# Decode scores taken earlier: sixteen page pairs in the first eight slots of a head group

## The chip, the cores and the metric

One core of a Trainium2 chip runs the whole kernel. The metric is the time of one execution on the device in microseconds (us), the median over runs.

## The reference

One layer of a hybrid decoder is computed for a prompt of 1024 tokens and for 8 sequences that decode one token each against 4096 cached tokens. An adaLN modulation and an RMSNorm give `h`, one projection gives eight parts, and two branches follow:

```python
hc, bc, cc, gc, q, k, v, ga = jnp.split(h @ w_in, ...)
conv_y = conv3(cc * hc)
ya = _rmsnorm(bc * conv_y, g_conv) * jax.nn.silu(gc)
z = q.k / sqrt(64) + b_sb                                 # per head
log_keep = where(mask, log_sigmoid(-z), 0)
a = where(mask, exp(log_sigmoid(z) + sum of log_keep between s and t), 0)
yb = _rmsnorm(a @ v, g_attn) * jax.nn.silu(ga)
y = x + gate * _rmsnorm(concat(ya, yb) @ w_out, g_post)
```

For the decode rows `k` and `v` are 32 pages of 128 tokens for each sequence, gathered from a pool by a page table. All values are float32.

## The kernel before

The program has five instruction streams that meet only in semaphores: TensorE (PE), VectorE (DVE), ScalarE (ACT), GpSimd (POOL) and SyncE (SP), whose queue issues most DMAs. After a start (loads, modulation, transposes) the work is done in four **head groups** of two heads and 128 channels each. Then comes the output projection with the residual.

A group is written as a loop over 32 **slots** in each stream, with a different body in each; a stream goes through its own slots in order, and the slots of different streams are tied by waits alone. In slots 0 to 7 PE does products of the input projection and of the values. From slot 8 on, the prompt's attention runs in 24 **units** (slot = unit + 8), and the products of the input projection (a block scheme with seven products for each pair of parts; `S1`, `S2`, `S4` are sums of weights that POOL makes in `weight_sum`) fill PE in between. One unit is a chain: PE writes scores (`scores`), DVE clamps two units at a time (`clamp`, L1211), ACT does three activations, DVE a scan and a subtraction (`log_weights`, L1225 and L1231), one slot later PE transposes the result (`turn`, L1590), ACT exponentiates, and PE multiplies by the values. In slot t DVE runs `log_weights` of unit t - 9, then (in even slots) `clamp` of units t - 8 and t - 7, then the reductions for the page pairs of slot t - 1. PE's `turn` in slot t is for unit t - 9 as well.

Beside it, each group handles two decode sequences. Their keys come in **pairs** of pages (512 KB): SP loads a pair into one of four buffers (`kring`), POOL multiplies it by the query (L622) into one of two buffers (`prod`), DVE sums each head's products (`reduce_pair`, L1201). Pairs 0 to 15 are one sequence, 16 to 31 the other. `pairs_at(slot)` says which pairs SP, POOL and DVE handle in a slot: two in each of slots 0 to 5 (pairs 0 to 11), then one in each of 6, 7, 8, 9, 11, 12, 13, 15, and so on to 31. A product waits for its keys and for the reduction two pairs before it; a load waits for the product four pairs before it. The pages of values are loaded by the same queue of SP, in an order that is fixed by slot, and used by PE (`value_quad`).

When a sequence's 16 pairs are reduced, its scores go through POOL (`decode_scores`: add the bias), ACT (`decode_logs`: five activations), POOL (`decode_softplus`: one addition), PE (`cumulate`: four matmuls with 256 columns counted as two pairs in the trace), DVE (`decode_log_weights`, in slot 14) and ACT (`decode_a`, in slot 19). For the first sequence of a group these stand in slots 10, 11, 12 and 13 of their streams. In POOL's slots 7 to 10, `weight_sum` steps 0 to 3 make `S1`, `S2`, `S4` and one sum in place for the second pair of parts; step 0 stands ahead of the slot's products of pages, steps 1 to 3 behind them. PE needs them in slots 9, 11, 12 and 13.

In the first group the query rows arrive late, and in DVE's slots 0 and 5 `gates` waits for PE and stands ahead of the next slot's reductions.

Of the kernel before, what the change touches and what calls it, by code (L numbers as in the profile page):

```python
# [58 lines left out]
SLOTS = 32  # L59
ACT_SET = "natural_log_exp_and_others"  # L60
# [36 lines left out]
def first_col(u):  # L97

    return QC - P * UNITS[u][2]


def pairs_at(slot):

    if slot < 6:
        return (2 * slot, 2 * slot + 1)
    late = [s for s in range(6, SLOTS) if s < 10 or s % 2 or s % 4 == 0]
    return (12 + late.index(slot),) if slot in late else ()


def pieces_at(u):  # L110
# [14 lines left out]
def stick_breaking_mixer(nc, x_prompt, x_sample, c_prompt, c_sample, cache_k, cache_v, state_conv,  # L125
# [4 lines left out]
    with ctx:  # L130
# [401 lines left out]
        def _(pool):  # L532
# [20 lines left out]
            def decode_scores(g, k, first):  # L553

                pool.wait_ge(red_done, 32 * g + 16 * (k + 1))
                if not (first and k == 0):
                    pool.wait_ge(d_a, 2 * g + k)
                pool.tensor_tensor(zb[:, :].rearrange("p (h r) -> p h r", h=NH), zd[:, k],
                                   bsb[:, :].unsqueeze(2).to_broadcast([P, NH, PAGES]), ALU.add).then_inc(d_zb, 1)

            def decode_softplus(g, k):

                pool.wait_ge(d_ln, 2 * g + k + 1)
                pool.wait_ge(d_rise, 2 * g + k + 1)
                pool.tensor_tensor(spd[:, :], spd[:, :], zx[:, :], ALU.add).then_inc(d_sp, 1)
# [41 lines left out]
            def body(g, first, last):  # L607
                for t in range(SLOTS):

                    if t == 7:  # L610
                        weight_sum(g, 1, 0)
                    if t == 12:
                        decode_softplus(g, 0)
                    if not first and t in (0, 1):
                        weight_sum(g, 0, 2 + t)
                    for p in pairs_at(t):
                        if p % 16 == 0:
                            pool.wait_ge(q_full[p // 16], 16 * g + 16)
                        pool.wait_ge(k_full[p % 4], 32 * (8 * g + p // 4 + 1))
                        if not (first and p < 2):  # L620
                            pool.wait_ge(red_done, 32 * g + p - 1)
                        pool.tensor_tensor(  # L622
                            prod[:, p % 2].rearrange("p (j c) -> p j c", j=2), kring[:, p % 4],
                            qb[:, p // 16].unsqueeze(1).to_broadcast([P, 2, HALF]), ALU.mult).then_inc(prod_ready, 1)
                    if t == 10:
                        decode_scores(g, 0, first)
                    if t in (8, 9, 10):
                        weight_sum(g, 1, t - 7)
                    if t in (18, 20, 21, 23):
                        weight_sum(g, 2, (18, 20, 21, 23).index(t))  # L630
                    if t in (24, 30):
                        silu_min(g, t // 30)
                    if t == 26:
                        silu_mul(g, 0)
                silu_mul(g, 1)
                decode_scores(g, 1, first)
                if not last:
                    weight_sum(g + 1, 0, 0)
                decode_softplus(g, 1)
                if not last:  # L640
                    weight_sum(g + 1, 0, 1)
# [18 lines left out]
        def _(act):  # L660
            def run(out, in_, func, done, **kw):
                nc.scalar.activation(out, in_, func, **kw).then_inc(done, 1)  # L662
# [192 lines left out]
                run(av[:, u % 3, 0:P * UNITS[u][2]], ps[:, Z + u % 3, 0:P * UNITS[u][2]], ACT.Exp, a_ready)  # L855

            def body(g, first, last):
                for t in range(SLOTS + 1):
                    u = t - 8
                    if 0 <= u < NU:  # L860
                        lo, head = first_col(u), UNITS[u][3]
                        act.wait_ge(zc_ready, NU * g + u + 1)
                        if not (first and u < 2):
                            act.wait_ge(lw_ready, NU * g + u - 1)
                        run(rise[:, u % 2, lo:QC], ps[:, Z + u % 3, 0:QC - lo], ACT.Relu, rise_ready,
                            bias=bsh[:, bass.ds(2 * g + head, 1)])
                        z = sp[:, lo:QC]
                        if not (first and u < 1):
                            act.wait_ge(ln_done, NU * g + u)
                        run(z, zc[:, u % 3, lo:QC], ACT.Exp, exp_done)  # L870
                        act.wait_ge(exp_done, NU * g + u + 1)
                        run(ps[:, Z + u % 3, 0:QC - lo], z, ACT.Ln, ln_done, bias=1.0)
                    if u >= 1:
                        weights(g, u - 1, first)
                    if first and t < 6:
                        evac_qk(g, t)
                    if t == (6 if first else 0):
                        evac_v(g, first, 0)
                    if not first and t < 7:
                        for i, j in ((), ((0, 1), (0, 5)), ((0, 2), (0, 6)), (), ((0, 4), (1, 1), (1, 5)),  # L880
                                     ((1, 2), (1, 6)), ())[t]:
                            evac_st(g, first, last, i, j)
                    if t in (4, 6) and not first:
                        squares(g - 1, t // 6)
                    if t == 7:
                        evac_v(g, first, 1)
                        if not first:
                            evac_st(g, first, last, 1, 4)
                        evac_v(g, first, 2)
                        key_rows_copy(g, 0, first)  # L890
                    if t == 8:
                        key_rows_copy(g, 1, first)
                    if t == 19:
                        out_copy(g)
                    if t >= 8 and t < SLOTS and u % 2 == 1:
                        i = u // 2
                        for back, j in {0: ((-1, 4), (0, 1)), 1: ((0, 5), (0, 2), (0, 6)), 2: ()}[i % 3]:
                            if i or not back:
                                evac_st(g, first, last, 2 + i // 3 + back, j)
                    if first and t in (1, 5):  # L900
                        gate_strips(t // 5)
                    if t == 10:
                        key_rows_copy(g, 2, first)
                    if t in (21, 27):
                        silu_step(g, t // 27, 0)
                    if t in (23, 29):
                        silu_step(g, t // 29, 1)
                        silu_step(g, t // 29, 2)
                    if t in (25, 31):
                        silu_end(g, t // 31)  # L910
                    if t == 11:
                        decode_logs(g, 0)
                    if t == 19:
                        decode_a(g, 0, first)

                evac_st(g, first, last, 5, 4)
                evac_b(g, last, 0)
                decode_logs(g, 1)
                evac_b(g, last, 1)
                evac_b(g, last, 2)  # L920
                decode_a(g, 1, first)
# [7 lines left out]
            for n in range(OUT_UNITS):  # L929
                t, j = divmod(n, 2)  # L930
# [414 lines left out]
        def _(pe):  # L1345
# [77 lines left out]
            def body(g, first, last_):  # L1423
# [227 lines left out]
                for t in range(8, SLOTS + 2):  # L1651
                    u = t - 8
                    if u < NU and u % 2 == 0:
                        scores(u)
                    if u % 2 == 0 and u >= 4:
                        outputs(u - 4)
                    page_values(t)
                    if u < NU:
                        for i, j, ks in pieces_at(u)[0]:
                            product(i, j, ks)  # L1660
                    else:
                        project_b(u - NU, range(0, 4))
                    if 1 <= u <= NU:
                        turn(u - 1)
                    if u == NU:
                        product(5, 4)
                    if u < NU:
                        for i, j, ks in pieces_at(u)[1]:
                            product(i, j, ks)
                    else:  # L1670
                        project_b(u - NU, range(4, KT))
                    if t == 13:
                        cumulate(0)
                    if t in (8, 10):
                        key_rows(t // 2 - 3)
                    if t == 18 and not first:
                        own_heads_T(1)
# [137 lines left out]
```

## Time and profile before

| | |
|---|---|
| median of 3 runs (lowest to highest) | 843.7 us (841.34 to 844.4) |
| the profiled execution, its own time | 843.7 us |
| its span in the trace | 842.0 us |
| mean granted clock of TensorE | 0.987 |
| busy: PE, DVE, POOL, ACT | 94%, 64%, 51%, 41% |
| read from and written to HBM | 185.25 MB, 11.66 MB |

All times in the rows count from the start of the span in us. The groups follow each other at a distance of about 159 us; the unit 4 transposes, for instance, start at 126.56, 283.46, 442.19 and 601.19. In a timeline row stand the start, the length, the engine, the line, the operation, output and inputs, the count, and in brackets how long the engine stood idle before it and what ended that. A row with a count covers several instructions in sequence. A busy share is no measure of distance to the bound by itself: what is to be read is which engine waits in a stretch, and for whom.

### The profile page before, as it was taken

The numbers are of one execution on the slowest core, as the hardware profiler recorded it, in microseconds if no ns is written. First come the engines' busy times: TensorE is split into PE (matmuls) and PEld (weight loads), VectorE is DVE, ScalarE is ACT, GpSimd is POOL, SyncE is SP. The second block draws the span as 40 slices with busy tenths as digits, with TensorE's granted clock in tenths as the row PEclk, the third lists the DMA queues.
The fourth block names the chain that finished last, engine by engine and source line by source line (L and its number), as shares of the span: only waits on it lengthen the run. The fifth ranks groups of instructions, "written<-read, shape, count | busy, mean of one in ns | idle before, by whom it ended". The sixth has DMA issues, their size and how long they took to land. (4 is left out here: it accounts for less than half of the span.)

```text
span 842.0 us, 14505 instructions
## 1 busy us (share of the span) xinstructions
PE 793.6 (94%) x4445; PEld 521.4 (62%) x4445; DVE 540.7 (64%) x739; ACT 349.1 (41%) x722; POOL 429.5 (51%) x230
## 2 busy tenths in 40 slices
PE   0899999999999999999999999999999999999995
PEld 0455776666787676668866766787566664443442
DVE  2576679786585888838759786585788844223334
ACT  6310155775122667811255685122557821121122
POOL 0104896574787577566965475787566620100000
PEclk9989999999999999999999999999999999999998
DMA  8999767577689888776898776879877787564001
GB/s 325 325 328 302 226 224 221 183 233 228 227 257 311 260 257 263 241 240 217 292 290 263 251 236 203 271 234 311 275 222 250 227 281 316 144 207 139 38 26 52
DMA packets 131072, 197.85 MB, mean 235 GB/s; under 512 B 10026, under 2 KB 51031, under 8 KB 130995
## 3 DMA queue, kind: packets, MB, share of 16 engines
q1 hardware_dynamic: 99794, 181.20, 65.6%
q10 hardware_dynamic: 31200, 15.73, 6.6%
q8 instruction: 35, 0.57, 0.3%
q14 instruction: 43, 0.34, 0.1%
HBM read 185.25 MB, written 11.66 MB: 234 GB/s over the span
## 5 line engine op out<-in xcount | busy, mean ns | idle before, releaser
L622 POOL TENSOR_TENSOR prod<-ring,qb 128x1024 f32<-128x1024 f32 x128 | 308.7, 2427 | 199.8 <-DMA ring<-in_cache_k_dram 90.6
L1347 PE MATMUL ps<-hT,wsl 128*128 128x258 f32 (+1 forms) x640 | 174.7, 419 | 0.0
L1201 DVE TENSOR_REDUCE zd<-prod 128x16 f32<-128x1024 f32 x128 | 154.3, 1213 | 26.5 <-POOL prod L622 26.1
L1347 PEld LDWEIGHTS ps<-hT,wsl 128*128 128x128 f32 x640 | 119.3, 191 | 54.1 <-issue 19.8
L1347 PE MATMUL ps<-xT,wS 128*128 128x258 f32 x352 | 92.1, 385 | 0.0
L1347 PE MATMUL ps<-xT,wsl 128*128 128x258 f32 x352 | 89.5, 386 | 1.4 <-DVE gab L1082 0.9
L1211 DVE TENSOR_SCALAR zc<-ps,bsb 128x512 f32<-128x512 f32 (+3 forms) x96 | 54.8, 612 | 46.4 <-PE ps L1347 46.4
L1347 PE MATMUL ps<-ring,apad 128*8 128x512 f32 (+1 forms) x608 | 82.4, 623 | 1.8 <-DMA ring<-in_cache_v_dram 1.5
L662 ACT ACTIVATE rise<-ps,bsh 128x512 f32<-128x512 f32 (+3 forms) x96 | 55.3, 576 | 50.2 <-DVE zc L1211 50.1
L1347 PEld LDWEIGHTS ps<-xT,wsl 128*128 128x128 f32 x352 | 62.9, 190 | 21.3 <-issue 6.0
L1225 DVE TENSOR_TENSOR_SCAN ps<-rise,ps 128x512 f32<-128x512 f32 (+3 forms) x64 | 65.5, 1024 | 13.2 <-ACT ps L662 13.1
L662 ACT ACTIVATE av<-ps 128x512 f32<-128x512 f32 (+3 forms) x96 | 46.6, 486 | 65.0 <-PE ps L1590 63.7
L1347 PEld LDWEIGHTS ps<-xT,wS 128*128 128x128 f32 x352 | 62.1, 190 | 16.2 <-issue 9.5
L1347 PEld LDWEIGHTS ps<-wsl,hT 128*128 128x128 f32 (+1 forms) x576 | 63.5, 181 | 6.2 <-issue 4.9
L1347 PE MATMUL ps<-wsl,hT 128*128 128x128 f32 (+1 forms) x576 | 66.5, 275 | 0.0
L1590 PE MATMUL ps<-ident,zc 128*128 128x128 f32 x288 | 48.1, 276 | 8.3 <-DVE zc L1231 8.3
L1231 DVE TENSOR_TENSOR zc<-zc,ps 128x512 f32<-128x512 f32 (+3 forms) x96 | 52.9, 551 | 2.2
L655 POOL TENSOR_TENSOR rs<-ss,half 128x1 f32<-128x1 f32 x8 | 4.4, 545 | 91.1 <-DVE ss L1329 91.1
L1590 PEld LDWEIGHTS ps<-ident,zc 128*128 128x128 f32 x288 | 35.6, 141 | 23.0 <-DVE zc L1231 15.5
L662 ACT ACTIVATE sp<-zc 128x512 f32<-128x512 f32 (+3 forms) x96 | 49.7, 518 | 0.0
L662 ACT ACTIVATE ps<-sp 128x512 f32<-128x512 f32 (+3 forms) x96 | 47.5, 495 | 3.0
L1347 PEld LDWEIGHTS ps<-av,vN 128*64 128x64 f32 x576 | 30.5, 136 | 27.6 <-issue 25.8
(239 smaller groups left out, 1021.7 us busy)
## 6 DMA issues: line engine op xcount, KB each, us to landing
ring<-in_cache_k_dram SPq DMA_DIRECT2D x256, 256.0 KB, 3.6
ring<-in_cache_v_dram SPq DMA_DIRECT2D x256, 256.0 KB, 3.2
wsl<-in_w_in_dram ACTq DMA_DIRECT2D x30, 512.0 KB, 6.8
ring<-in_w_ada_dram SPq DMA_DIRECT2D x6, 2048.0 KB, 11.0
xT<-in_x_prompt_dram SPq DMA_DIRECT2D x2, 2048.0 KB, 10.0
out_dram<-oT SPq DMA_DIRECT2D x8, 512.0 KB, 4.4
ring<-in_x_prompt_dram SPq DMA_DIRECT2D x8, 512.0 KB, 8.6
xT<-y_parts SPq DMA_DIRECT2D x6, 512.0 KB, 10.3
```

Source lines behind the costliest of these rows:

```text
L622: pool.tensor_tensor(prod[:, p % 2].rearrange("p (j c) -> p j c", j=2), kring[:, p % 4], qb[:, p // 16].unsqueeze(1).to_broadcast([P, 2, H ...
L655: pool.tensor_tensor(rs[:, 20 + t % 2:21 + t % 2], ss[:, 20 + t % 2:21 + t % 2], half[:, 0:1], ALU.pow).then_inc(m_rstd, 1)
L662: nc.scalar.activation(out, in_, func, **kw).then_inc(done, 1)
L1201: v.tensor_reduce(zd[:, t // 16, :, r:r + 2], prod[:, t % 2].rearrange("p (j h d) -> p h j d", j=2, h=NH), AX_X, ALU.add)\
L1211: v.tensor_scalar(zc[:, u % 3, lo:QC], ps[:, Z + u % 3, 0:QC - lo], bsb[:, bass.ds(2 * g + h, 1)], CLAMP, ALU.add, ALU.min).then_inc(zc_re ...
L1225: v.tensor_tensor_scan(back(sums), back(rise[:, par_, lo + 1:QC + 1]), back(sums), start, ALU.add, ALU.add).then_inc(scan_done, 1)
L1231: v.tensor_tensor(zc[:, u % 3, lo:QC], zc[:, u % 3, lo:QC], sums, ALU.subtract)\
L1347: return nc.tensor.matmul(out, l, r, start=start, stop=stop, skip_group_check=True)
L1590: last = nc.tensor.transpose(ps[:, Z + u % 3, P * j:P * (j + 1)], zc[:, u % 3, lo + P * j:lo + P * (j + 1)], ident[:, :])
```

## The change

Five edits. `pairs_at` gives two pairs to each of slots 0 to 7 (pairs 0 to 15) and one to each of 8, 9, 11, 13, 14, 15, 17, 19, 20, 21, 23, 25, 26, 27, 29 and 31; this holds for SP's loads, POOL's products and (one slot later) DVE's reductions. The first sequence's `decode_scores` stands in POOL's slot 8, `decode_logs` in ACT's slot 9, `decode_softplus` in POOL's slot 10, now behind the products of the slot, and `cumulate(0)` in PE's slot 12. ACT loads its table set once more at the start of each group, four times in all.

```diff
 def pairs_at(slot):
 
-    if slot < 6:
+    if slot < 8:
         return (2 * slot, 2 * slot + 1)
-    late = [s for s in range(6, SLOTS) if s < 10 or s % 2 or s % 4 == 0]
-    return (12 + late.index(slot),) if slot in late else ()
+    late = [s for s in range(8, SLOTS) if s % 2 or s % 6 == 2]
+    return (16 + late.index(slot),) if slot in late else ()
...
                     if t == 7:
                         weight_sum(g, 1, 0)
-                    if t == 12:
-                        decode_softplus(g, 0)
                     if not first and t in (0, 1):
                         weight_sum(g, 0, 2 + t)
                     for p in pairs_at(t):
...
+                    if t == 8:
+                        decode_scores(g, 0, first)
                     if t == 10:
-                        decode_scores(g, 0, first)
+                        decode_softplus(g, 0)
                     if t in (8, 9, 10):
                         weight_sum(g, 1, t - 7)
...
             def body(g, first, last):
+                act.preload_act_table_set(ACT_SET)
                 for t in range(SLOTS + 1):
...
-                    if t == 11:
+                    if t == 9:
                         decode_logs(g, 0)
...
-                    if t == 13:
+                    if t == 12:
                         cumulate(0)
```

## Rows read from the trace of the kernel before

**Rows 1.** Page, part 1: busy us (share of the span) xinstructions

```profile
PE 793.6 (94%) x4445; PEld 521.4 (62%) x4445; DVE 540.7 (64%) x739; ACT 349.1 (41%) x722; POOL 429.5 (51%) x230
```

**Rows 2.** Waits of PE: line, releaser, total us, times, longest

```profile
PE ps L1356 <- DMA pages<-in_page_table_dram: 10.7, 1, 10.7
...
PE ps L1353 <- DVE gab L990: 10.1, 1, 10.1
...
PE ps L1590 <- DVE zc L1231: 8.3, 17, 1.0
```

**Rows 3.** Timeline, POOL, first group: start, us, instruction, idle before

```profile
78.54 23.23 POOL L622 TENSOR_TENSOR prod<-ring,qb 128x1024 f32<-128x1024 f32 x10 [3.27 <-DVE zd L1201]
...
106.24 2.35 POOL L622 TENSOR_TENSOR prod<-ring,qb 128x1024 f32<-128x1024 f32 x1 [4.47 <-DVE zd L1201]
...
108.55 1.27 POOL L591 TENSOR_TENSOR wS<-wsl 128x512 f32<-128x512 f32 x1
...
119.33 0.62 POOL L558 TENSOR_TENSOR zb<-zd,bsb 128x256 f32<-128x256 f32 x1
```

**Rows 4.** Timeline, DVE, first group

```profile
113.47 0.42 DVE L1225 TENSOR_TENSOR_SCAN ps<-rise,ps 128x128 f32<-128x128 f32 x1
113.93 0.29 DVE L1231 TENSOR_TENSOR zc<-zc,ps 128x128 f32<-128x128 f32 x1
...
119.16 0.69 DVE L1225 TENSOR_TENSOR_SCAN ps<-rise,ps 128x256 f32<-128x256 f32 x1
119.88 0.42 DVE L1231 TENSOR_TENSOR zc<-zc,ps 128x256 f32<-128x256 f32 x1
```

**Rows 5.** Timeline, PE, first group

```profile
114.88 0.27 PE L1590 MATMUL ps<-ident,zc 128*128 128x128 f32 x1
...
120.36 0.44 PE L1590 MATMUL ps<-ident,zc 128*128 128x128 f32 x2 [0.56 <-DVE zc L1231]
...
126.56 0.55 PE L1590 MATMUL ps<-ident,zc 128*128 128x128 f32 x3 [0.54 <-DVE zc L1231]
...
127.82 0.59 PE L1347 MATMUL ps<-spd,ntri 128*128 128x256 f32 x2
...
131.52 0.70 PE L1347 MATMUL ps<-xT,wsl 128*128 128x258 f32 x2 [0.92 <-DVE gab L1082]
```

**Rows 6.** Timeline, DVE, second group

```profile
266.27 0.79 DVE L1211 TENSOR_SCALAR zc<-ps,bsb 128x128 f32<-128x128 f32 x2 [6.65 <-PE ps L1347]
266.97 1.21 DVE L1201 TENSOR_REDUCE zd<-prod 128x16 f32<-128x1024 f32 x1
...
274.86 0.42 DVE L1231 TENSOR_TENSOR zc<-zc,ps 128x256 f32<-128x256 f32 x1
```

**Rows 7.** Timeline, PE, second group

```profile
276.05 0.38 PE L1590 MATMUL ps<-ident,zc 128*128 128x128 f32 x2
...
283.46 0.55 PE L1590 MATMUL ps<-ident,zc 128*128 128x128 f32 x3 [0.82 <-DVE zc L1231]
...
293.23 0.65 PE L1590 MATMUL ps<-ident,zc 128*128 128x128 f32 x4 [0.51 <-DVE zc L1231]
```

**Rows 8.** Timeline, SP's queue, second group

```profile
241.72 5.02 SPq L392 DMA_DIRECT2D ring<-in_cache_k_dram  x6
...
263.32 0.86 SPq L392 DMA_DIRECT2D ring<-in_cache_k_dram  x2
```

**Rows 9.** DMA issues at 263 to 264.5 us: KB each, median us to landing

```profile
ring<-in_cache_k_dram SPq DMA_DIRECT2D x2, 256.0 KB, 5.2
```

**Rows 10.** Groups by line, ACT: the table load

```profile
L665 ACT ACT_TABLE_LOAD x1 | 1.3, 1283 | 0.8 <-PEq L1802 0.8
```

**Rows 11.** Timeline, ACT, start of the second group

```profile
228.25 0.60 ACT L662 ACTIVATE vN<-ps 128x512 f32<-128x512 f32 x1 [5.09 <-PE ps L1347]
```

**Rows 12.** Windows, PE: stretch, length, busy, granted clock, DMA share, GB/s

```profile
699.00:702.00 3.00, 2.41 (x5) 0.83 1.03 396
702.00:705.40 3.40, 3.40 (x6) 0.65 1.05 410
```

## Prediction

> **What bounds the kernel now.** I read the page's busy shares first: PE is busy for 793.6 of 842.0 us, no other engine for more than two thirds [rows 1]. The waits of PE say where its other 48 us are: two single waits of 10.7 and 10.1 us belong to the start, and the largest entry that recurs in the groups is 8.3 us in 17 waits of the transpose (L1590) for DVE's subtraction (L1231) [rows 2]. So in the four groups PE is the bound, and an edit can gain there only what is left of these waits, about 2 us in a group; it can lose as much as it makes DVE late. The timelines then show what makes DVE late. DVE goes through its stream in order, and each reduction stands ahead of the next `log_weights`; a reduction waits for POOL's product. POOL's products thereby stand on PE's path as soon as POOL is behind. In the first group POOL is behind: after ten products it stands idle for 4.47 us until 106.24, as DVE is held by `gates`, and from there it works without a pause to the bias addition at 119.33 [rows 3]. In the second group it has time to spare.
>
> **The first group, step by step.** The change puts products 13, 14 and 15 and `S1` in POOL's slots 6 and 7, and DVE must reduce 14 and 15 ahead of the scan of unit 0. A product takes 2.31 us from start to start (106.24 to 108.55), `S1` 1.25, the bias addition 0.6 [rows 3]. Product 12 still starts at 106.24, since the reductions that release it are not moved. Product 13 ends at 108.55 + 2.31 = 110.9, `S1` at 112.1, products 14 and 15 at 114.45 and 116.8. A reduction takes 1.2 us [rows 6], so DVE is free for unit 0 at 118.0; its scan and subtraction take 0.42 and 0.29 [rows 4], with the step between them 0.75, and PE's transpose can start at 118.8 where it started at 114.88 [rows 5]: **3.9 us later**. Next, product 16 (to 119.1), the bias addition (119.7), `S2` (120.95) and product 17 (123.3) stand in sequence on POOL; reduction 17 ends at 124.5 and the scan and subtraction of unit 2 (0.69 and 0.42) at 125.65 [rows 4]. PE's transpose of unit 2 was at 120.36 [rows 5]: **5.3 us later**. Behind that nothing binds so tightly: product 18 ends at 129, its reduction at 130.2, unit 4 is ready at 131.7, and PE gets to that transpose by its own work at about 131.4 plus the 0.9 us of `cumulate`, which it now has ahead of it. So the old wait of 0.54 us there is gone. The wait of 0.92 us for L1082 goes too, for the most part: one reduction less (1.2 us, slot 13) stands ahead of it on DVE [rows 5]. 5.3 - 0.5 - 0.8 gives **+4.0 us** for the first group. All later work of PE shifts by it, since PE has no idle time in the groups to take it up [rows 2]. Bounds: +3 if the other waits shrink too, +5.3 if none does.
>
> **The clock.** PE's new idle stretches are 3.9 us and 1.5 to 2 us. The nearest that the trace has is in the output stage: in 699 to 702 PE was busy for 2.41 of 3.00 us after an idle stretch of 2 us, and the granted clock of that and the next window was 0.83 and 0.65, that is, some 3.4 us at 1.2 instead of 2.4 GHz [rows 12]. That costs half of 3.4 us, 1.7 us. Here much of the slow stretch would lie beside PE's second wait, where PE is not the bound. I take **+0.5 us** of 0 to 1.7. The Trainium skill ("TensorE: Matmul & The Clock Gate", "HAM oscillation — how this bites in real kernels") says in the same sense that waits between bursts of matmuls throw the array back to half rate; by it the full price would be charged, and the sum would be 1.2 us higher.
>
> **The other three groups.** I work on the second. Here the keys of pairs 14 and 15 come in time for slot 7, and the products end near 266. DVE's clamps start at 266.27, as PE lets them, and a reduction follows at 266.97, ends at 268.1 [rows 6]; a second one ends at 269.3, so unit 0 is ready at 270.1, just ahead of its transpose. Product 16 waits for reduction 14 and runs from 268.3 to 270.6; bias addition 271.2, `S2` 272.45, product 17 274.8, reduction 276.0, unit 2 ready at 277.1. Before, it was ready at 275.3 and transposed at 276.05 [rows 6, 7]: a new wait of 1.05 us. Two old waits, 0.82 us at 283.46 and 0.51 us at 293.23 [rows 7], go: PE comes to the first later, with `cumulate` and 1.05 us ahead of it, and ahead of the second DVE has one reduction less. That is -0.3 us a group. Against it stands SP's queue: three pairs take 5.02 us from the first issue to the end, 2.1 us each [rows 8], and pairs 16 and 17 now stand ahead of the values for slot 12. The queue ended with pair 15 at 264.2 [rows 8]; two pairs more make 268.4, and 5.2 us to landing [rows 9] make 273.1 to 273.6 for pair 17, where POOL wants it at 272.45. This takes away 0 to 1.1 us. I take -0.15 us a group, **-0.5 us** for three, with bounds of -1 and +1.5 a group: the lower one if pair 17 is early and all waits in slots 13 to 15 go, the upper one if keys and values both land late.
>
> **Edits at no cost.** The four table loads take 1.28 us each [rows 10]. At the start of groups two to four ACT stands idle for 5.09 us ahead of its first evacuation [rows 11], which hides one; in the first group it stands ahead of an evacuation that PE needs only after another chunk of the projection. Uncovered they would cost 5.1 us in all. ACT's five activations of `decode_logs` in slot 9 take about 1.6 us and end near 273 in the second group, as DVE's next clamps do. `cumulate` is only moved; it waits for a sum that is ready about 4 us earlier in every group but the first, where PE is late by as much. POOL's in-place sum and `S4` end 3 us or more before PE uses them.
>
> **The sum.** 4.0 + 0.5 - 0.5 = +4.0 us. On the profiled execution's 843.7 us (842.0 us of span and 1.7 around it, and equal to the median of the runs) that is **847.7 us**. What a measurement of this kernel can tell from no change is about 0.5%, 4.2 us, so this lies at the edge between the same and slower.
>
> **The rivals.** (a) The wait for pair 17 and late values recur at full price in all four groups: +1.5 us in three, and +5.3 and the clock's 1.7 in the first, 855 at most and 852 typically. For it: the queue has only a short wait left there. Against it: the price needs both at once. (b) PE's lag in the first group is mostly taken up by waits that vanish in slots 13 to 15, in all groups, as DVE has two reductions less from slot 10 on: +3 - 3 x 1.0 = 0, about 843.5. For it: 17 waits of just that kind. (c) The other side: DVE's load from slot 12 on is what sets PE's waits, and the two reductions moved out of it relieve it by more than POOL's lag costs. It decides if POOL's product 15 of the first group ends before 113, so that the scan of unit 0 keeps its place. Then 2.5 us of waits go in the first group and 1.5 in each other: -7, 837; with half of it 839.5. Against it: the product would have to start by 110.7, when `S1` and products 13 and 14 alone keep POOL until 114.45. (d) ACT's table loads are not hidden, as ACT has to drain: +5.1 on top of the forecast, 853. Against it: 5.09 us of cover in three of four places. That the edits don't act at all is excluded, since slots are fixed in the order of the streams.
>
> **How the numbers follow.** Forecast as worked out: 0.52, its own range 845.3 to 849.8, a bit less than half of it above 847.9. (a) 0.19, slower. (b) 0.16, the same. (c) 0.09, faster. (d) 0.04, slower. Slower: 0.23 + 0.19 + 0.04 = 0.46; the same: 0.29 + 0.16 = 0.45; faster 0.09. The range from 842.5 to 852.5 leaves out most of (c) and the upper part of (a) and (d), in all under 2 in 10.
>
> **What would show it.** In the profile after, DVE's reductions 14 and 15 of the first group should wait for POOL's product, DVE's scan of unit 0 should start near 118.0 and PE should show two waits for L1231 of about 3.9 and 1.5 to 2 us near 118.8 and 125.7; the transpose of unit 4 should start near 131.7 to 132.3. In the second to fourth group the distance between the same transposes should stay at 158.6 to 159 us, with a wait of about 1 us in slot 11 and none in slots 13 and 15. It would be wrong if the first group's transposes kept their times, if PE waited in slots 10 to 12 of each group for values or weights, or if the clock fell again and again in the groups.

## The result, and the profile after

The changed kernel takes 856.08 us in the median of 4 runs (855.65 to 857.3), the kernel before beside it 843.11 us (841.34 to 844.4): a ratio of 1.0157, with a 95% interval of 1.0135 to 1.018. It is slower by 13 us, three times the 4.0 us that were forecast, and above the range's end of 852.5 us. The profiled execution took 854.16 us, a span of 852.4 us, 10.4 us more than before; so the readings below account for 10.4 us of it. The other 2.5 us of the medians stand in executions without a trace: 0.6 us because the profiled execution of the kernel before was longer than its median, and 1.9 us because that of the changed kernel was the shortest of its five.

The page first, parts 1 and 2 (busy us and share by engine; the granted clock of TensorE in tenths in 40 slices):

```profile
PE 793.9 (93%) x4445; PEld 522.7 (61%) x4445; DVE 542.4 (64%) x739; ACT 355.2 (42%) x726; POOL 429.3 (50%) x230
...
PEclk9989999999999999999999999999999999899998
```

PE has the same number of instructions as in [rows 1], and its busy time grew by 0.3 us; DVE's grew by 1.7 us and ACT's by 6, of which the four table loads are 5.1. So nearly the whole loss is idle time of PE. Its waits (line, releaser, total us, times, longest):

```profile
PE ps L1591 <- DVE zc L1232: 13.6, 14, 4.4
...
PE ps L1348 <- DMA ring<-in_cache_v_dram: 6.4, 4, 2.9
```

The first answers to the 8.3 us of [rows 2] and has grown by 5.3. The second has grown by 4.9; it was one wait before:

```profile
PE ps L1347 <- DMA ring<-in_cache_v_dram: 1.5, 1, 1.5
```

Where they fall, in the timeline of PE:

```profile
119.61 0.47 PE L1591 MATMUL ps<-ident,zc 128*128 128x128 f32 x1 [4.43 <-DVE zc L1232]
...
126.41 0.33 PE L1591 MATMUL ps<-ident,zc 128*128 128x128 f32 x1 [0.21 <-DVE zc L1232]
...
278.42 0.62 PE L1348 MATMUL ps<-ring,apad 128*8 128x512 f32 x4 [1.18 <-DMA ring<-in_cache_v_dram]
...
285.18 0.33 PE L1591 MATMUL ps<-ident,zc 128*128 128x128 f32 x1 [2.68 <-DVE zc L1232]
```

The first two are units 0 and 2 of the first group, which answer to 114.88 and 120.36 in [rows 5]. The last two are in the second group: the values for slot 10, a wait that the trace before does not have at all, and unit 2 in slot 11, which answers to 276.05 in [rows 7]. To see what each group costs I take the transpose of unit 16 (slot 25), which PE reaches in every kernel after the stretch in question. Its times in the profiles, and the distances between them, in us (the first column of numbers counts from the start of the last matmul of `gate_sums`, at 100.56 and 100.70 us, so that the start of the program is left out):

| kernel | first group | second | third | fourth |
|---|---|---|---|---|
| before | 72.26 | 158.81 | 158.73 | 159.01 |
| after | 77.18 | 160.96 | 159.92 | 161.51 |
| difference | +4.9 | +2.2 | +1.2 | +2.5 |

The sum is 10.8, the start adds 0.1, and the output stage gives 0.5 back; there the wait for `y_parts` fell from 1.97 to 0.26 us and one for values grew from 1.46 to 2.90, which is 0.3 of the 0.5.

**In the first group the chain is as forecast.** DVE's timeline there:

```profile
115.37 1.22 DVE L1202 TENSOR_REDUCE zd<-prod 128x16 f32<-128x1024 f32 x1 [1.81 <-POOL prod L620]
117.67 1.22 DVE L1202 TENSOR_REDUCE zd<-prod 128x16 f32<-128x1024 f32 x1 [1.08 <-POOL prod L620]
118.81 0.42 DVE L1226 TENSOR_TENSOR_SCAN ps<-rise,ps 128x128 f32<-128x128 f32 x1
119.26 0.29 DVE L1232 TENSOR_TENSOR zc<-zc,ps 128x128 f32<-128x128 f32 x1
```

Reductions 14 and 15 stand ahead of the scan of unit 0 and wait for POOL; the scan begins at 118.81 (forecast: 118.0) where it began at 113.47 [rows 4]. The 0.8 us between forecast and trace are there from product 12 on: it starts at 107.13, not at 106.24 [rows 3], as a step of `gates` on DVE ahead of it (L1043) took 2.53 us instead of 1.77. The clock did fall (windows of PE: stretch, length, busy, granted clock, DMA share, GB/s):

```profile
117.00:120.00 3.00, 0.39 (x2) 0.94 1.11 369
120.00:123.00 3.00, 3.00 (x11) 0.50 1.01 338
```

After 4.43 us without a matmul the clock was 1.2 GHz for about 3.4 us, most of it while PE was busy, so that PE itself came late for unit 2 and its wait there was 0.21 us instead of the 2 us forecast. But there was a wait: unit 2 still came at the time that DVE set, so the slow stretch took the place of a wait and cost nothing here.

**The other groups are not as forecast.** POOL in the second group, around pair 17:

```profile
273.22 2.36 POOL L620 TENSOR_TENSOR prod<-ring,qb 128x1024 f32<-128x1024 f32 x1 [1.74 <-DVE zd L1202]
275.53 0.62 POOL L558 TENSOR_TENSOR zb<-zd,bsb 128x256 f32<-128x256 f32 x1
276.11 1.29 POOL L598 TENSOR_TENSOR wS<-wS,wsl 128x512 f32<-128x512 f32 x1
280.46 2.35 POOL L620 TENSOR_TENSOR prod<-ring,qb 128x1024 f32<-128x1024 f32 x1 [3.06 <-DMA ring<-in_cache_k_dram]
```

and DVE behind it:

```profile
282.85 1.22 DVE L1202 TENSOR_REDUCE zd<-prod 128x16 f32<-128x1024 f32 x1 [4.57 <-POOL prod L620]
283.98 0.69 DVE L1226 TENSOR_TENSOR_SCAN ps<-rise,ps 128x256 f32<-128x256 f32 x1
```

Product 17 stands idle for 3.06 us for its keys, DVE 4.57 us for the product, and the scan of unit 2 is behind DVE. And SP's queue, with the landing times of what was issued from 268.5 to 273 us (KB each, median us to landing):

```profile
268.83 3.85 SPq L392 DMA_DIRECT2D ring<-in_cache_v_dram  x4
...
273.90 0.85 SPq L392 DMA_DIRECT2D ring<-in_cache_k_dram  x2
```

```profile
wsl<-in_w_in_dram ACTq DMA_DIRECT2D x2, 512.0 KB, 9.6
ring<-in_cache_v_dram SPq DMA_DIRECT2D x4, 256.0 KB, 6.0
```

The same values for slot 10 before the change (SP's queue, and what was issued from 258 to 262 us):

```profile
258.85 2.92 SPq L392 DMA_DIRECT2D ring<-in_cache_v_dram  x4
```

```profile
ring<-in_cache_v_dram SPq DMA_DIRECT2D x4, 256.0 KB, 3.3
```

They are now issued 4.9 us later (with the group's shift of 5.05 us taken off), as two more pairs of keys, 15 and 16, stand ahead of them; that is just beside two loads of weights from ACT's queue, and they need 6.0 us. That is the part that the prediction had no term for. Their issue also takes 3.85 us where it took 2.92, and pair 17 stands behind it. Pair 17 itself (issued from 273.5 to 275 us) landed no slower than the 5.2 us of [rows 9], in the median of its two pages:

```profile
ring<-in_cache_k_dram SPq DMA_DIRECT2D x2, 256.0 KB, 5.1
```

### The profile page after: what moved, and what is told of

It reads as the page before. It is cut to its first block and busy times, and to the rows that moved or that the text cites. A ratio compares the mean times of both kernels' runs of the same rounds, so it can differ in the third digit from the quotient of the medians.

```text
span 852.4 us, 14509 instructions
## 1 busy us (share of the span) xinstructions
PE 793.9 (93%) x4445; PEld 522.7 (61%) x4445; DVE 542.4 (64%) x739; ACT 355.2 (42%) x726; POOL 429.3 (50%) x230
## 5 line engine op out<-in xcount | busy, mean ns | idle before, releaser
L1348 PE MATMUL ps<-hT,wS 128*128 128x258 f32 x176 | 47.6, 392 | 0.0
```

The costliest lines, as they stand in the source:

```text
L1348: return nc.tensor.matmul(out, l, r, start=start, stop=stop, skip_group_check=True)
```

## The experiments

The medians beside the kernel before, with the ratio of the runs and its interval; and the same distances as above, from one profile each. A profile need not be of a typical execution: that of "reductions later" took 842.49 us, 3.7 us less than its median, so its row of distances looks better than the kernel is.

| kernel | median us | ratio | first | second | third | fourth |
|---|---|---|---|---|---|---|
| pairs only | 855.61 | 1.0162 (1.012 to 1.0203) | 78.1 | 161.7 | 160.6 | 162.4 |
| tables only | 840.21 | 0.9993 (0.9966 to 1.0021) | 73.3 | 158.1 | 157.9 | 158.2 |
| first group only | 845.43 | 1.005 (1.0026 to 1.0074) | 76.7 | 158.0 | 159.3 | 158.8 |
| later groups only | 850.2 | 1.0099 (1.0062 to 1.0136) | 72.0 | 162.7 | 162.0 | 162.4 |
| values first | 862.63 | 1.0238 (1.0191 to 1.0285) | 77.2 | 163.3 | 163.9 | 164.4 |
| reductions later | 846.16 | 1.0056 (1.0034 to 1.0077) | 75.6 | 158.3 | 158.0 | 158.8 |
| half product | 837.75 | 0.994 (0.992 to 0.9961) | 71.4 | 157.0 | 158.0 | 157.9 |
| half pages | 841.83 | 1.0015 (0.9997 to 1.0033) | 76.0 | 157.9 | 158.3 | 158.5 |
| weights later | 855.35 | 1.0155 (1.0124 to 1.0187) | 76.4 | 164.1 | 162.4 | 161.0 |
| before, reductions later | 837.59 | 0.9951 (0.9934 to 0.9969) | 71.9 | 157.3 | 157.2 | 157.2 |
| combined | 841.86 | 1.0003 (0.9988 to 1.0018) | 71.9 | 157.9 | 159.4 | 158.9 |
| later groups, reductions later | 842.37 | 1.0019 (0.9996 to 1.0043) | 71.9 | 158.7 | 158.3 | 158.8 |

**Which edit, and in which groups.** Four kernels take the change apart: `pairs_at` gets a flag by group, and the decode slots are chosen by another (shortened).

```diff
-NEW_PAIRS = NEW_DECODE = lambda g: True         # the change
+NEW_PAIRS, NEW_DECODE = lambda g: True, lambda g: False   # pairs only, no table loads
+NEW_PAIRS = NEW_DECODE = lambda g: False        # tables only
+NEW_PAIRS = NEW_DECODE = lambda g: g == 0       # first group only, no table loads
+NEW_PAIRS = NEW_DECODE = lambda g: g > 0        # later groups only, no table loads
```

> The new order of page pairs alone, in all four groups; the decode chain stays in its old slots 10 to 13 and the three added table loads are gone. Theory 1 (the loss is all the pair order: VectorE is held by late products in the first group, and SP's queue brings the values for slot 10 and the keys of pair 17 late in the others): 855 to 857 us, with the waits of PE in slots 9 to 11 as in the changed kernel. Rival (the early decode chain, ahead of the weight sum S2 on POOL and of ACT's evacuations, costs half or more): 846 to 850 us.

> The kernel before with the four table loads at the starts of the groups alone. Theory 1: 843 us, no change, as ACT is idle there for 3.8 to 5 us. Rival (a table load drains ACT and delays PE or the weight loads): 848 us or more, 5.1 us for four.

> All edits but the table loads in the first group only, the other three as before. Theory 1: +5 us on the kernel before, 848 us. Rival (the first group's lag is made up in the later groups, whose own change costs it all): 843 to 845 us.

> All edits but the table loads in groups two to four only, the first as before. Theory 1: 5.9 us by the profile of the changed kernel (2.2 + 1.2 + 2.5) and up to 8 by the medians, 849 to 851 us; together with the run of the first group alone the two losses should add up to that of the change. Rival (the loss of the later groups is a consequence of the first group's lag, which sets the phase of the transfers): 843 to 845 us.

All four go by theory 1, though the first group alone costs 4.0 us and not 5. The pair order alone has the whole loss (1.0162 against 1.0157); the moved decode chain, by the difference of these two, and the tables change nothing that can be measured. The first group costs 0.5%, the later ones 1.0%; ratios of 1.005 and 1.0099 make 1.015 together, and the change has 1.0157. The later groups' loss is thus no consequence of the first group's lag. PE's waits in the second group, with the first as before, are the same two (timeline of PE, later groups only):

```profile
273.89 0.62 PE L1355 MATMUL ps<-ring,apad 128*8 128x512 f32 x4 [1.73 <-DMA ring<-in_cache_v_dram]
...
280.35 0.33 PE L1598 MATMUL ps<-ident,zc 128*128 128x128 f32 x1 [2.38 <-DVE zc L1239]
```

Their distances grew by 3.2 to 3.9 us here, and by 1.2 to 2.5 in the profile of the changed kernel. The clock has a large part in that. Here it fell behind the waits in all three later groups, in the profile of the changed kernel only in the fourth (windows of PE, later groups only, columns as above):

```profile
280.00:283.50 3.50, 3.15 (x12) 0.65 0.86 278
438.00:441.00 3.00, 3.00 (x12) 0.52 1.08 351
604.50:608.50 4.00, 3.82 (x15) 0.61 1.00 335
```

In each of the three, the new waits less the old ones that went make 2.0 to 2.8 us, and the distance grew by about 1.2 us more than that. In the changed kernel's profile the same holds for the fourth group, and the second and third, where the clock stayed, grew by no more than their waits. So about 1.2 us is what a fall of the clock costs in such a group.

The second run of the table is also a warning: with the table loads alone the last three distances are 0.7 to 0.9 us shorter than before and the first is 1.0 us longer, and the medians say that nothing changed. Distances of one profile are good to about 1 us a group, no better.

**The order in SP's queue.**

```diff
 for t in range(SLOTS):
+    if t >= 8:
+        load_quad(g, first, t + 2)
     for p in pairs_at(t):
         ...                       # keys
-    load_quad(g, first, t + 2)
+    if t < 8:
+        load_quad(g, first, t + 2)
```

> The changed kernel, but in SP's slots from 8 on the pages of values are issued ahead of the slot's page pairs of keys, so that the values for slot 10 go out some 2 us earlier and the key pairs 2 to 4 us later. Theory 1 (order in SP's queue): PE's wait for values in slot 10 (1.2, 0.4 and 2.0 us) goes, its wait for unit 2 in slot 11 grows by as much or more as the keys of pair 17 come later: 855 to 860 us. Rival (the bytes in flight decide and not their order): no change in either wait, 856 us.

Slower still, 862.63 us, above the 855 to 860 of theory 1. The wait for values in slot 10 is gone, and the wait for DVE has moved to unit 1 and is longer (timeline of PE; 4.01 and 5.08 us in the next two groups):

```profile
281.94 0.48 PE L1602 MATMUL ps<-ident,zc 128*128 128x128 f32 x1 [3.26 <-DVE zc L1243]
```

Whatever the queue puts second comes too late. The order decides who waits, not whether. The clock fell behind the long waits as well: in the second group the granted clock was 0.50 in all of 284 to 288 us.

**VectorE's order.**

```diff
-if t > 0:
+if 0 < t < 8:
     for p in pairs_at(t - 1):
         reduce_pair(g, p)
+if t > 8:
+    for p in pairs_at(t - 2):
+        reduce_pair(g, p)
```

> The changed kernel, but from slot 8 on VectorE does the reductions of a pair one slot later, so behind the next unit's scan instead of ahead of it. Theory 1 (VectorE is held in order by POOL's late products): the waits of PE for unit 0 and unit 2 shrink to under 1 us in all groups, 4 us back in the first and 1 to 2.5 in the others: 845 to 849 us. Rival (POOL's chain itself is needed by PE, through S2 and S4): the waits only move to the products with wS in slots 11 and 12, 854 us or more.

846.16 us, as theory 1 says: of the 1.57% that the change costs, 1.0% comes back with no transfer and no product moved in the streams. In the later groups the waits for unit 2 are gone and, of the new ones, only those for values are left (0.5 to 1.6 us). In the first group 3.3 us of loss stay; there product 14 and 15 hold DVE behind unit 0 instead of ahead of it, and PE waits twice (timeline of PE):

```profile
118.44 0.33 PE L1602 MATMUL ps<-ident,zc 128*128 128x128 f32 x1 [1.62 <-DVE zc L1243]
...
123.25 0.33 PE L1602 MATMUL ps<-ident,zc 128*128 128x128 f32 x1 [1.48 <-DVE zc L1243]
```

These stand at units 1 and 2. A wait of 0.45 us for POOL's `wS` shows the rival's path too, but small.

**POOL's rate, and the bytes.** Two kernels leave work out and keep all orders.

```diff
-pool.tensor_tensor(prod[...], kring[:, p % 4], qb..., ALU.mult)                  # 128x1024
+pool.tensor_tensor(prod[...][:, :, 0:256], kring[:, p % 4][:, :, 0:256], ...)    # half product
...
-sp_e.dma_start(dst[:, j, :], src)                                                # 256 KB
+sp_e.dma_start(dst[:, j, 0:256], src[:, 0:256])                                  # half pages
```

> The changed kernel with POOL's product over half of each page's columns (1.2 us instead of 2.3), all transfers as they are; the decode scores thereby leave out half of each product. Theory 1 for the first group (POOL's rate): the first group's loss of 5 us goes. For the others theory 1 says that keys and values come late by SP's queue, so about 1.2 us a group comes back in slot 11 at most, and the waits for values stay: 847 to 851 us. Rival (POOL's rate is the cause in all groups): 840 to 843 us.

> The changed kernel with half of the columns of each page transferred, keys and values, by as many issues in the same order; the rest of each page is left out. Theory 1 in its form that the transfers are slow because they run beside the weights' transfers: landing falls from 5 to 6 us to 3 us, the waits for values in slot 10 go and pair 17 starts 2 to 3 us earlier, the first group's 5 us stay: 847 to 850 us. Rival (the issue times in SP's queue alone decide): waits as in the changed kernel less 1 us, 854 us.

Half product: 837.75 us, below even the 840 to 843 of the rival, and here my theory fell. The waits for values went although no transfer was made smaller. SP's queue shows why (half product, second group):

```profile
260.65 3.07 SPq L398 DMA_DIRECT2D ring<-in_cache_v_dram  x4
...
264.95 0.33 SPq L398 DMA_DIRECT2D ring<-in_cache_k_dram  x1
```

A key pair's issue waits for the product four pairs before it, and everything behind it in the queue waits too. With POOL faster, the values for slot 10 go out at 260.65 and not at the changed kernel's 268.83 (less 5.7 us for the distance between the two kernels at unit 16 of the first group: 2.5 us earlier), ahead of the weights. POOL's rate thus reaches SP's queue and, by it, the values: SP waits for POOL's products for 35.7 us in 24 waits in the changed kernel, where it was 28.1 in 16 before.

Half pages: 841.83 us, far from its rival's 854 and below the 847 to 850 of theory 1. The later groups are as fast as before, the first keeps 3.7 us of its lag, and the waits for values in slot 10 are gone. So the same loss goes by either hand: by issuing earlier or by moving less. In the first group the clock did not fall in this profile, and the two waits are split as forecast (PE, half pages: timeline, then windows):

```profile
118.15 0.33 PE L1599 MATMUL ps<-ident,zc 128*128 128x128 f32 x1 [3.19 <-DVE zc L1240]
...
124.96 0.44 PE L1599 MATMUL ps<-ident,zc 128*128 128x128 f32 x2 [1.83 <-DVE zc L1240]
```

```profile
117.00:120.00 3.00, 1.85 (x11) 1.00 0.96 273
120.00:123.00 3.00, 3.00 (x16) 1.00 0.28 92
```

**The weights beside the pages.**

```diff
-load_w(g, HC_, 1)         # ACT, slot 7
-load_w(g, CC_, 2)         # ACT, slot 7
...
+if t == 12:
+    if not first:
+        load_w(g, HC_, 1)
+    load_w(g, CC_, 2)
```

> The changed kernel with ACT's two loads of weights (CC and, from the second group on, HC, 512 KB each) issued in ACT's slot 12 instead of slot 7, where they run beside SP's values for slot 10 and keys of pair 17. Theory (these weights slow the pages' transfers from 3 us to 5 and 6 us): the wait of PE for values in slot 10 goes and pair 17 starts 1 to 2 us earlier, 2 us a group from the second on: 849 to 851 us. Rival (the pages are late only because SP issues them behind POOL's products): the waits stay, 855 us or more.

In slots 10 and 11 the mechanism was as expected, but the time was not: 855.35 us, the rival's number with none of its waits. The values for slot 10 land in 2.8 us (DMA issues from 268 to 272.6 us), and product 17 follows `S2` at once (timeline of POOL; the third line is products 19 and 20):

```profile
ring<-in_cache_v_dram SPq DMA_DIRECT2D x4, 256.0 KB, 2.8
```

```profile
274.92 1.27 POOL L604 TENSOR_TENSOR wS<-wS,wsl 128x512 f32<-128x512 f32 x1
276.16 2.36 POOL L628 TENSOR_TENSOR prod<-ring,qb 128x1024 f32<-128x1024 f32 x1
...
295.21 4.65 POOL L628 TENSOR_TENSOR prod<-ring,qb 128x1024 f32<-128x1024 f32 x2 [9.41 <-DMA ring<-in_cache_k_dram]
```

PE's timeline then has the wait that I had forecast for slot 11 (1.05 us), and a new one in slot 15:

```profile
280.88 0.33 PE L1600 MATMUL ps<-ident,zc 128*128 128x128 f32 x1 [0.81 <-DVE zc L1241]
...
300.73 0.47 PE L1600 MATMUL ps<-ident,zc 128*128 128x128 f32 x1 [3.99 <-DVE zc L1241]
```

The weights are now issued at 285.4, beside pair 19's keys, which need 6.4 us; POOL stands idle for 9.41 us and DVE's reduction of pair 19 holds unit 6. Those keys were also issued 1.4 us later than in the changed kernel (287.77 against 287.62, with 1.2 us of distance taken off), behind a store of 512 KB in SP's queue, and PE stood there earlier, as its waits in slots 10 and 11 had shrunk. The 1 MB of weights has to be moved in any case, and in this order of pairs both places tried for it hit pages that somebody waits for.

**Versions that might beat both.** The reductions one slot later on the kernel before; the same with the change in the later groups and the weights moved; and the same without the weights moved.

> The kernel before with VectorE's reductions one slot later from slot 8 on, behind the next unit's scan. Theory (VectorE's in-order wait for POOL's products makes the waits of PE in slots 13 and 15): 1 to 1.5 us less a group, 836 to 839 us. Rival (the waits come from the sum of VectorE's work, or products come later as their buffers come free later): 841 to 843 us.

> The first group as before; in the others the change's pair order and decode slots; reductions one slot later from slot 8 on and the two loads of weights in ACT's slot 12 in all groups; no added table loads. Theory: the waits for values and for units 2, 4 and 6 all go, 835 to 838 us. Rival (the later weights come late for S1 of the third pair or for the products): 842 us or more.

> The first group as before, all edits but the table loads in groups two to four, and the reductions one slot later from slot 8 on in all groups. It differs from the run of the later groups alone only by the place of the reductions. Theory (VectorE, held in order for pair 17, turns a late transfer into a wait of PE): of that run's loss all but the waits for values in slot 10 goes, and the waits for unit 2 go: 838 to 842 us. Rival (late transfers cost PE as much by another path, through S2 and S4): 846 us or more.

The first is faster than the kernel before by 0.49% (interval 0.31 to 0.66%), 837.59 against 841.01 us. PE's waits for DVE fell from 8.3 us in 17 to this, and the wait of 0.82 us at 283.46 in [rows 7] is gone:

```profile
PE ps L1601 <- DVE zc L1242: 4.4, 13, 0.7
```

The combined kernel is no faster than before (1.0003), 841.86 us against the 835 to 838 expected, and so nearer to its rival: its waits of 0.3 us in slot 11 are small, but 0.5 to 0.6 us come back in slots 14 and 15 of the third and fourth group. The last one has 1.0019 (842.37 us, just above the 838 to 842 expected): of the 1.0% that the change costs in the later groups, the place of the reductions gives back 0.8. What is left there are the waits for values in slot 10, 1.32, 1.00 and 0.94 us. The difference between the last two kernels, 0.5 us in the medians, is inside both intervals.

## Why the prediction was wrong

By its own steps:

- **The bound** was right: PE's busy time stayed, and every microsecond lost is a wait of PE.
- **The first group, +4.0 us and +0.5 us for the clock.** 4.9 us in the profile, 0.5% (about 4.2 us) in the run of that group alone, so their sum of 4.5 fits. The chain through products 13 to 15 and the in-order reductions came out as given, 0.8 us later throughout. The terms are another matter. Unit 2 was 5.9 us later (the start's 0.1 us taken off) and not 5.3, the waits that went gave 0.9 us back and not 1.3 (the one for L1082 only fell from 0.92 to 0.58), and the clock's +0.5 was nothing in the profile: its fall after the first wait made PE late by less than DVE was. The larger of the two delays counts, and not their sum. That the total fits is in part luck.
- **The table loads and the decode chain at no cost** was right: nothing in the tables-only run, and the pairs-only run has the full loss.
- **The other three groups, -0.5 us**, is the step that failed. They cost 5.9 us in the profile and 8.8 us in the run of them alone (850.2 against 841.38). The sum had a new wait of 1.05 us in slot 11, 1.33 us of old waits gone, and 0 to 1.1 us for a late pair 17. The times up to the end of `S2` came out within about 0.3 us; then two terms were wrong. First, I gave the values for slot 10 no term of their own. I had worked out that more key pairs stand ahead in SP's queue, but only asked when pair 17 would land for it; that the values for slot 10 go out 4.9 us later as well stood in no term. The profile has 1.18, 0.35 and 2.01 us of waits for them. Second, product 17 started 3.06 us after POOL was ready for it, and I had allowed 0 to 1.1 us. Its landing was as taken from [rows 9], 5.1 against 5.2 us in the median of its two pages; but I took the issue of SP's queue at a steady 2.1 us a pair, ending at 268.4, and it ended at 269.7 with the group's shift taken off, as the values ahead of it took 3.85 us to issue, and the later of its two pages needed 6.0 us. The two old waits in slots 13 and 15 did go, as forecast, 1.2 to 1.5 us a group; they were all that the groups gained. In the fourth group the clock's fall, which I had counted in the first group alone, comes on top.
- **The edge of -1 to +1.5 us a group** was therefore too narrow above, and rival (a), which had the mechanism (late pair 17 and late values, in every group), got 0.19 and a typical 852 us. Its argument against, that the price needs both at once, was no argument: both hang on the same queue and the same stretch, so when one is late the other is.
- Rivals (b), (c) and (d) did not happen. With the half product this order of pairs has groups of 157.0 to 158.0 us instead of 158.7 to 159.0, which might speak for (c); but no run has the half product in the kernel before, so it isn't shown that the order has a part in it.

What stays open: where the 1.9 us are by which the median of the changed kernel lies above its profiled execution. The mean granted clock is on record for each execution, 0.985 in the profiled one of 854.16 us and 0.981 to 0.983 in the four of 855.65 to 857.3. By an estimate from these, a mean lower by 0.002 to 0.004 over some 854 us is a loss of 1.7 to 3.4 us. That agrees with a clock that fell in one or two later groups more, as it did in the run of the later groups alone; without a trace it isn't shown. And the half-product and half-page runs show that POOL's rate and the bytes each suffice to remove the later groups' loss; how much each has in the changed kernel they do not separate, since each acts on the other's wait through the queue.

## What to carry to other kernels

When work is moved ahead in a queue that several streams share, list everything behind it until the next idle time of that queue, and price each one's landing beside what other queues issue in its new place, not by its landing time in the old one. A producer that is only just in time on an engine that works in order is to be priced by who stands behind the waiting instruction: here the same order of pairs cost 13 us with the reductions ahead of the scan and 5 us with them behind it. And of the edits tried that leave no work out, the one that gave most back was none that makes the late thing earlier, but the one that lets the instruction that everyone needs pass ahead of it.

## What the runs showed of the hardware

A transfer of 256 KB for the values landed in 2.8 us with nothing of ACT's queue beside it, in 3.3 us in the kernel before, and in 6.0 us beside two loads of 512 KB, which themselves needed 9.6 us. The clock went to 1.2 GHz after a wait of PE of 4.43 us in the first group, and again in the fourth group after the wait of 2.01 us for values, each time for about 3.4 us in which PE was nearly always busy; after the wait of 2.68 us in the second group it did not fall. So a wait of 2 us may cost up to 1.7 us more, half of the 3.4, or nothing. The windows (changed kernel; stretch, length, busy, granted clock, DMA share, GB/s):

```profile
283.00:286.00 3.00, 0.82 (x5) 1.00 0.96 323
286.00:290.00 4.00, 4.00 (x28) 1.00 1.03 289
598.00:600.50 2.50, 0.49 (x6) 1.00 1.07 386
600.50:604.00 3.50, 3.50 (x15) 0.56 1.09 374
```

The Trainium skill says in "TensorE: Matmul & The Clock Gate" ("HAM oscillation — how this bites in real kernels") that gaps between bursts return the array to half rate. The trace agrees behind the waits of 4.43 and 2.01 us, and not behind that of 2.68 us. By that page the prediction would have charged the full price in the first group; where PE had a second wait behind the gap, for unit 2, the slow stretch took the place of most of that wait instead of adding to it. The table load took 1.28 us beside 3.79 us of idle time that ACT still had, and nothing in the medians.
